# Six slots instead of eight in the ring of gathered expert rows of a two-layer diffusion backbone

## The chip, the cores and the metric

The kernel runs on one core of one Trainium2 chip. The metric is device time in microseconds of one execution; a shown time is the median of several runs. Engines are named as in the profile: PE (TensorE), DVE (VectorE), ACT (ScalarE), POOL (GpSimd) and SP (SyncE), the last of which only issues transfers here.

## The reference

Two layers over 256 latent tokens and 256 context tokens of width 1024, all in float32. Each layer has a mixer (pooling, attention, a matrix memory) and behind it a feed-forward block that retrieves experts. This block is what the change touches:

```python
def block(hb):                                   # 128 tokens x 1024
    q = (hb @ w_q).reshape(P, PEER_HEADS, 2, PEER_DKEY // 2)
    s = jnp.einsum('phcd,hcnd->phcn', q, subkeys)
    top_v, top_i = lax.top_k(s, PEER_TOPK)       # 16 of 128, twice per head
    cand = top_v[:, :, 0, :, None] + top_v[:, :, 1, None, :]
    best, flat = lax.top_k(cand.reshape(P, PEER_HEADS, PEER_TOPK * PEER_TOPK), PEER_TOPK)
    ...
    expert = i1 * PEER_KEYS + i2                 # 8 heads x 16 = 128 experts per token
    g = jax.nn.softmax(best, axis=-1)
    a = jax.nn.gelu(jnp.einsum('pd,phkd->phk', hb, u_tab[expert]), approximate=False)
    return jnp.einsum('phk,phkd->pd', g * a, v_tab[expert])
```

Every token so reads 128 rows of u (1024 numbers each) and 128 rows of v. The context stream goes through this block in the first layer only.

## The kernel before, in words

The host lays u and v side by side, so one expert is one row of 2048 numbers, 8 KB. Tokens are taken in tiles of 128, one token per partition: four tiles in layer 0 (`TILES[0]`, context first), two in layer 1. For each tile there are 128 gathers, one for each of a token's 128 experts; a gather fetches one row for every partition, 1 MB in all, into a slot of the ring `ring`, which lies in the buffer `regA`. Gathers are numbered m = 0 to 511 in layer 0 and 0 to 255 in layer 1. `RING` (L65) is the number of slots. The trace shows these engines at work on gather m:

- POOL, `gather` (L377 to L387): waits for the indices of its group of 16 (`idx_ready`), and from m = RING on for value m - RING (`v_used`, L385), then issues the indirect DMA of L386. It does nothing else in this stage.
- DVE, `dot` (L1096): waits for the landing (one semaphore per slot, `landed`), multiplies the u half with the tokens' rows and sums up (L1104). Between dots it does a piece of the top-k search for heads that come later (`retrieve`, L1080).
- ACT, `gated` (L722): Gelu of the dot (L728), times the gate (L729), and from it a 128 x 128 diagonal matrix (L732). The diagonals have a ring of their own, of eight (`DIAGS`).
- PE, `values` (L1506): the diagonal times the v half of the slot, added into the two PSUM banks `acc` (L1513, four matmul instructions in the profile), then `v_used`.

Each engine works in the order in which its instructions are written. DVE, ACT and PE count in groups of 32 experts (`QUAD`), four to a tile. PE is written two experts behind (`BEHIND`), and does a piece of other work (`aside`, L1537) ahead of each value: the queries and scores of heads to come (L1461, L1480), in the last tile of layer 0 also the modulation of layer 1 (L1524). SP streams weight tiles of 1 MB for those through a ring of four, on another DMA queue.

A tile's sum has to leave `acc` before the next tile's first value may write there. ACT copies it in `sums_out` (L734, the copy is L739), and PE waits for `y_ready` ahead of that first value. In ACT's order the copy stands behind the first four experts of the next tile (L774):

```python
for n in range(QUAD):
    gated(Q, n)
    ...
    if n == 3 and r == 0 and i:
        sums_out(i - 1)
```

At the start of a layer the first gathers go out as soon as the first head's indices are there, while DVE still searches for the second head and ACT has not made a diagonal. At the end of a layer nothing is left to fetch; the next layer needs the last tile's result.

Of the kernel before, what the change touches and what calls it, by code (L numbers as in the profile page):

```python
# [61 lines left out]
PQ_TILES = HC * PDK // WT  # L62
LAYER_TILES = ADA_TILES + IN_TILES + OUT_TILES + PQ_TILES

RING = 8  # L65
DIAGS = 8
QUAD = 32
QUADS = P // QUAD
# [9 lines left out]
def gather_at(l, m):  # L78

    return P * FIRST[l] + m  # L80
# [35 lines left out]
def build(nc, x_in, c_in, par_in, con_in, w_in, uq_in, ukv_in, pw_in, sk_in, uv_tabs, out):  # L116
    with ExitStack() as ctx:
# [3 lines left out]
        def sem(name):  # L121
            return ctx.enter_context(nc.semaphore(name))

        def signal(name, first, second=None):
            return Signal(ctx, nc, name, first, first if second is None else second)
# [26 lines left out]
        def shaped(reg, off, a, b=None, c=None):  # L152
            if b is None:
                return reg[:, off:off + a]
            if c is None:
                return reg[:, off:off + a * b].rearrange("p (a b) -> p a b", a=a)
            return reg[:, off:off + a * b * c].rearrange("p (a b c) -> p a b c", a=a, b=b)

        ring = shaped(regA, 0, RING, 2 * D)
        diag = shaped(sqreg, 0, DIAGS, P)  # L160
# [154 lines left out]
        x_done = signal("x_done", *NT)  # L315
        landed = [sem(f"landed{i}") for i in range(RING)]
        s_out = sem("s_out")
# [27 lines left out]
        def _(g):  # L345
# [31 lines left out]
            def gather(l, m):  # L377

                at = gather_at(l, m)
                s = at % RING  # L380
                i, k = divmod(m, SLOTS)
                if m % PTOP == 0:
                    g.wait_ge(idx_ready.sem, idx_ready.at(l, m // PTOP + 1))
                if m >= RING:
                    g.wait_ge(v_used.sem, v_used.at(l, m - RING + 1))  # L385
                g.indirect_dma_start(ring[:, s, :], None, uv_tabs[l],  # L386
# [398 lines left out]
        def _(v):  # L785
# [26 lines left out]
            for l in range(DEPTH):  # L812
# [283 lines left out]
                def dot(Q, n):  # L1096

                    at = gather_at(l, Q * QUAD + n)
                    s = at % RING
                    i = Q // QUADS  # L1100
# [576 lines left out]
```

## Time and profile before

| | us |
|---|---|
| median of 3 runs | 2941.03 (2937.72 to 2944.94) |
| profiled execution, span from first to last instruction | 2932.5 |
| median less that span | 8.5 |
| PE busy | 2492.6 (85%) |
| DVE busy | 1624.7 (55%) |
| ACT busy | 1064.4 (36%) |
| POOL busy | 843.4 (29%) |
| chain that ended last: gathers | 44% |
| chain that ended last: PE, all lines | 40% |

The page gives the profiled execution's own time as its span alone; what lies around the span is read from the difference to the median. Layer 0's experts run from 540 to 1938 us, layer 1's from 2263 to 2918; the rest is the mixers. The page's 40 slices are 73.3 us each, and its line GB/s is what all DMA engines of the core moved in a slice. A timeline shows one instruction per row, at its end in brackets the idle time of its engine ahead of it and who ended that. The DMA share of a window is the mean busy share of the 16 DMA engines; it may read 1.01 or 1.02 when they are full.

### The profile page before, as it was taken

The page shows a single profiled execution, that of the slowest core. Times are in us where ns is not written, and L with a number is a line of the kernel's source. Part 1 is how long each engine was busy: PE and PEld are TensorE (multiplying, and loading weights), DVE is VectorE, ACT ScalarE, POOL GpSimd, SP SyncE. Part 2 cuts the span into 40 slices and gives each one's busy share as a digit, 9 for nine tenths or more (in the row PEclk, how much of TensorE's full clock was granted, in tenths as well). Part 3 has the DMA queues.
Part 4 walks back from the last instruction along what each step waited for, and adds up shares of the span by engine and source line. Part 5 has one row for each costly group of instructions (what it writes and reads, how often), then busy time and mean ns, then how long its engine had stood idle before and what let it go on. Part 6 is the DMA issues. An engine that isn't in the chain of part 4 may idle for free.

```text
span 2932.5 us, 23875 instructions
## 1 busy us (share of the span) xinstructions
PE 2492.6 (85%) x7216; PEld 1140.0 (39%) x7216; DVE 1624.7 (55%) x3860; ACT 1064.4 (36%) x3055; POOL 843.4 (29%) x796
## 2 busy tenths in 40 slices
PE   7998889898777789899778988979789998777777
PEld 2453553644222244344222323335457543222222
DVE  1042551666667766666666655431553676667764
ACT  2132440343433344433433333332441444343333
POOL 0100000244434443344333433310000444444342
PEclk9999979999999999999999999999899999999999
DMA  6233002699999999999999999942003999999998
GB/s 254 83 116 115 30 1 72 278 421 421 421 421 397 421 421 421 389 422 421 421 421 392 421 421 421 421 174 83 21 1 138 422 421 421 421 392 421 421 421 331
DMA packets 127313, 918.88 MB, mean 313 GB/s; under 512 B 14160, under 2 KB 15440, under 8 KB 15696
## 3 DMA queue, kind: packets, MB, share of 16 engines
q0 software_dynamic: 110592, 805.36, 66.3%
q1 hardware_dynamic: 15152, 102.69, 9.2%
q10 hardware_dynamic: 1440, 9.32, 0.8%
q8 instruction: 57, 0.93, 0.1%
q14 instruction: 72, 0.59, 0.1%
HBM read 916.25 MB, written 1.05 MB: 313 GB/s over the span
## 4 chain that ended last, share of the span: by engine, by line
DMA 44%; PE 40%; ACT 7%; DVE 6%; issue 3%; POOL 0%; ACTq 0%; SPq 0%; POOLq 0%; PEldq 0%; DVEq 0%
DMA regA<-uv_dram,idx 44%; PE bank L1513 14%; PE bank L1238 5%; PE bank L1436 3%; DVE regA L1104 3%; PE bank L1461 3%; PE bank L1202 2%; PE bank L1524 2%; PE bank L1248 1%; PE bank L1179 1%; PE bank L1358 1%; ACT sqreg L732 1%; PE bank L1394 1%; PE bank L1165 1%; PE bank L1298 1%
## 5 line engine op out<-in xcount | busy, mean ns | idle before, releaser
L1513 PE MATMUL bank<-regA,sqreg 128*128 128x512 f32 x3072 | 1509.2, 617 | 308.2 <-ACT sqreg L732 265.6
L386 POOL DMA_INDIRECT regA<-uv_dram,idx x768 | 820.8, 1069 | 1931.9 <-PE bank L1513 1134.7
L1104 DVE SCALAR_TENSOR_TENSOR regA<-regA,regB 128x1024 f32<-128x1024 f32 x768 | 941.4, 1226 | 700.9 <-DMA regA<-uv_dram,idx 699.9
L1513 PEld LDWEIGHTS bank<-regA,sqreg 128*128 128x128 f32 x3072 | 535.1, 190 | 1108.6 <-ACT sqreg L732 651.0
L728 ACT ACTIVATE regB<-regB 128x1 f32<-128x1 f32 x768 | 155.5, 202 | 1150.9 <-DVE regA L1104 1150.5
L732 ACT ACTIVATE sqreg<-con,regB 128x128 f32<-128x128 f32 x768 | 308.3, 401 | 25.2
L729 ACT ACTIVATE regB<-regB 128x1 f32<-128x1 f32 x768 | 226.2, 295 | 25.0
L1461 PE MATMUL bank<-hT,wring 128*128 128x256 f32 x768 | 214.9, 389 | 11.3 <-ACT hT L686 11.3
L1461 PEld LDWEIGHTS bank<-hT,wring 128*128 128x128 f32 x768 | 148.1, 196 | 141.1 <-issue 130.9
L1238 PE MATMUL bank<-hT,wring 128*128 128x512 f32 (+2 forms) x384 | 147.9, 543 | 12.5 <-ACT hT L426 9.4
L1238 PEld LDWEIGHTS bank<-hT,wring 128*128 128x128 f32 (+1 forms) x384 | 71.1, 191 | 88.5 <-issue 77.7
L1524 PE MATMUL bank<-wring,cS 128*2 128x256 f32 x384 | 99.2, 381 | 0.0
L1436 PE MATMUL bank<-hT,wring 128*128 128x512 f32 (+1 forms) x256 | 89.7, 512 | 3.4 <-PE bank L1436 1.9
L832 DVE SCALAR_TENSOR_TENSOR regA<-regA 8x512 f32<-8x512 f32 x2 | 1.4, 679 | 163.2 <-ACT regA L506 163.2
L1436 PEld LDWEIGHTS bank<-hT,wring 128*128 128x128 f32 x256 | 51.0, 202 | 41.7 <-issue 37.8
L605 ACT ACTIVATE regA<-bank,asm 128x512 f32<-128x512 f32 (+1 forms) x48 | 29.5, 614 | 102.0 <-DVE asm L903 101.0
L871 DVE TENSOR_REDUCE rowss<-regA 128x16 f32<-128x1536 f32 (+1 forms) x8 | 12.4, 1553 | 96.8 <-ACT regA L566 96.8
L1104 DVE DVE_READ_ACCUMULATOR regA<-regA,regB 128x1 f32 x768 | 63.6, 83 | 0.0
L1202 PE MATMUL bank<-wring,cS 128*2 128x256 f32 x256 | 60.2, 396 | 0.1
L997 DVE SCALAR_TENSOR_TENSOR xT<-bank,modT,xT 128x256 f32<-128x256 f32 x24 | 10.9, 481 | 86.1 <-PE bank L1436 86.1
L1358 PE MATMUL bank<-regA 128*64 128x128 f32 x320 | 52.5, 314 | 6.7 <-DVE hT L915 6.6
L1524 PEld LDWEIGHTS bank<-wring,cS 128*2 128x2 f32 x384 | 24.7, 83 | 83.6 <-issue 58.4
(206 smaller groups left out, 1867.6 us busy)
## 6 DMA issues: line engine op xcount, KB each, us to landing
wring<-w_dram SPq DMA_DIRECT2D x96, 1024.0 KB, 6.9
regA<-uv_dram,idx POOLq DMA_INDIRECT x768, 15.3
mlaw<-uq_dram ACTq DMA_DIRECT2D x2, 1152.0 KB, 8.5
xT<-x_dram ACTq DMA_DIRECT2D x1, 2048.0 KB, 12.4
mlaw<-ukv_dram ACTq DMA_DIRECT2D x2, 1024.0 KB, 9.3
subk<-sk_dram ACTq DMA_DIRECT2D x2, 1024.0 KB, 4.8
out_dram<-xT SPq DMA_DIRECT2D x1, 1024.0 KB, 4.8
con<-con_dram SPq DMA_DIRECT2D x1, 937.0 KB, 5.0
```

The source lines that it names most:

```text
L386: g.indirect_dma_start(ring[:, s, :], None, uv_tabs[l], bass.IndirectOffsetOnAxis(idx[:, i % 2, k:k + 1], 0)).then_inc(landed[s], 16)
L728: link(a.activation(gact[:, n:n + 1], araw[:, Q % 2, n:n + 1], ACT.Gelu))
L729: link(a.activation(coef[:, n:n + 1], gact[:, n:n + 1], ACT.Copy, scale=wts[:, Q % 2, n:n + 1]))
L732: a.activation(diag[:, m % DIAGS, :], ident, ACT.Copy, scale=coef[:, n:n + 1]).then_inc(diag_ready.sem, 1)
L1104: v.scalar_tensor_tensor(out=ring[:, s, 0:D], in0=ring[:, s, 0:D], scalar=1.0, in1=hrow[:, i % 2, :], op0=ALU.mult, op1=ALU.mult, accum_ou ...
L1202: mm = p.matmul(ps[6][0:2, f * WT:(f + 1) * WT], cS[:, k, :], wt[:, k, :], start=(k == 0), stop=(k == KC - 1))
L1238: mm = p.matmul(dst[0:m, 0:n], wt[:, k, o:o + m], hT[:, k, 0:n], start=(k == 0), stop=(k == KC - 1))
L1358: mm = p.matmul(ps[3][64 * f:64 * f + 64, 0:P], vrow[:, j, h * VD:(h + 1) * VD], pt[:, i % 2, j, :], start=(j == js[0]), stop=(j == 3))
L1436: mm = p.matmul(ps[4 + b % 2][:, 0:c1], wt[:, k, (b % 2) * P:(b % 2 + 1) * P], hT[:, k, 0:c1], start=(k == 0), stop=(k == KC - 1))
L1461: mm = p.matmul(ps[q % 2][:, 0:SEQ], wt[:, k, (q % 2) * P:(q % 2 + 1) * P], hT[:, k, s * SEQ:(s + 1) * SEQ], start=(k == 0), stop=(k == KC ...
L1513: mm = p.matmul(acc[:, f * 512:f * 512 + 512], diag[:, m % DIAGS, :], ring[:, s, D + f * 512:D + f * 512 + 512], start=(m % P == 0), stop= ...
L1524: mm = p.matmul(ps[j % 2][0:2, 0:WT], cS[:, k, :], wring[:, slot % WSLOTS, k, :], start=(k == 0), stop=(k == KC - 1))
```

## The change

```diff
-RING = 8
+RING = 6
```

`RING` sets the number of slots of `ring`, the number of landing semaphores, the slot and the count that each engine looks at for gather m, and the value for which POOL waits. The ring's memory is part of `regA`, whose size stays. `DIAGS` stays at 8, as do all orders.

Only POOL's waits differ. These are its instructions at the start of layer 0's gathers, with what each waits for; a row stands for as many as its x says, and `v_used` is the wait for an earlier value:

```order
 L372 TENSOR_TENSOR regA<-regA 128x2x256 [waits gp_step]
 L386 DMA regA<-uv_dram,idx 128x2048 [waits gp_step,idx_ready,x_mid]
-L386 DMA regA<-uv_dram,idx 128x2048 x7
-L386 DMA regA<-uv_dram,idx 128x2048 [waits v_used] x8
+L386 DMA regA<-uv_dram,idx 128x2048 x5
+L386 DMA regA<-uv_dram,idx 128x2048 [waits v_used] x10
 L386 DMA regA<-uv_dram,idx 128x2048 [waits v_used,idx_ready]
 L386 DMA regA<-uv_dram,idx 128x2048 [waits v_used] x15
```

Of the first 16 gathers seven used to follow the first without a wait on a value, now five do. Layer 1 has the same difference, and there is no other on any engine.

## Rows read from the trace of the kernel before

**Rows 1.** The page: DMA rate in the 40 slices; the costliest groups.
```profile
GB/s 254 83 116 115 30 1 72 278 421 421 421 421 397 421 421 421 389 422 421 421 421 392 421 421 421 421 174 83 21 1 138 422 421 421 421 392 421 421 421 331
...
L1513 PE MATMUL bank<-regA,sqreg 128*128 128x512 f32 x3072 | 1509.2, 617 | 308.2 <-ACT sqreg L732 265.6
L386 POOL DMA_INDIRECT regA<-uv_dram,idx x768 | 820.8, 1069 | 1931.9 <-PE bank L1513 1134.7
L1104 DVE SCALAR_TENSOR_TENSOR regA<-regA,regB 128x1024 f32<-128x1024 f32 x768 | 941.4, 1226 | 700.9 <-DMA regA<-uv_dram,idx 699.9
```

**Rows 2.** Chain of waits from 1008 to 1032 us: start us, us, what.
```profile
1008.54 2.00 PE bank L1513 x4
...
1010.79 15.31 DMA regA<-uv_dram,idx
...
1026.13 1.24 DVE regA L1104 x2
...
1028.41 2.00 PE bank L1513 x4
```

**Rows 3.** The instructions of line L386: transfers from issue to landing.
```profile
DMA to landing us min/median/max: 5.4/15.3/21.4
```

**Rows 4.** Timeline of POOL, 879 to 899: start us, us, engine, line, what, [idle before, releaser].
```profile
879.50 1.13 POOL L386 DMA_INDIRECT regA<-uv_dram,idx  x1 [2.88 <-PE bank L1513]
...
885.62 0.94 POOL L386 DMA_INDIRECT regA<-uv_dram,idx  x1 [1.26 <-PE bank L1513]
898.27 0.94 POOL L386 DMA_INDIRECT regA<-uv_dram,idx  x1 [11.71 <-PE bank L1513]
```

**Rows 5.** Timeline of ACT, 890 to 896.
```profile
893.16 1.00 ACT L739 ACTIVATE regB<-bank 128x1024 f32<-128x1024 f32 x1
```

**Rows 6.** Timeline of PE, 886 to 896.
```profile
894.22 2.07 PE L1513 MATMUL bank<-regA,sqreg 128*128 128x512 f32 x2 [8.87 <-ACT regB L739]
```

**Rows 7.** Timeline of DVE, 898 to 908: dots of gathers 134, 135, 136 and 137.
```profile
898.45 1.23 DVE L1104 SCALAR_TENSOR_TENSOR regA<-regA,regB 128x1024 f32<-128x1024 f32 x1
...
900.91 1.23 DVE L1104 SCALAR_TENSOR_TENSOR regA<-regA,regB 128x1024 f32<-128x1024 f32 x1 [0.32 <-DMA regA<-uv_dram,idx]
...
903.74 1.22 DVE L1104 SCALAR_TENSOR_TENSOR regA<-regA,regB 128x1024 f32<-128x1024 f32 x1 [1.00 <-DMA regA<-uv_dram,idx]
...
907.50 1.22 DVE L1104 SCALAR_TENSOR_TENSOR regA<-regA,regB 128x1024 f32<-128x1024 f32 x1 [1.92 <-DMA regA<-uv_dram,idx]
```

**Rows 8.** Windows: stretch, length, busy time of each engine, PE clock, DMA share, GB/s.
```profile
560.00:575.00 15.00, 14.90 (x37) 7.79 (x38) 11.40 (x30) 7.13 (x26) 6.30 (x6) 0.89 1.02 424
896.00:902.00 6.00, 6.00 (x13) 2.63 (x12) 5.58 (x15) 1.80 (x6) 2.15 (x3) 0.84 0.54 190
1240.00:1276.00 36.00, 36.00 (x113) 19.91 (x112) 23.75 (x64) 12.78 (x43) 18.70 (x17) 1.00 1.00 409
1572.00:1640.00 68.00, 68.00 (x201) 24.51 (x200) 37.47 (x90) 20.49 (x69) 26.22 (x25) 1.00 1.00 409
```

**Rows 9.** Timeline of POOL: first gather after each other tile boundary.
```profile
1232.63 0.94 POOL L386 DMA_INDIRECT regA<-uv_dram,idx  x1 [13.57 <-PE bank L1513]
...
1568.79 0.94 POOL L386 DMA_INDIRECT regA<-uv_dram,idx  x1 [10.19 <-PE bank L1513]
...
2612.04 0.94 POOL L386 DMA_INDIRECT regA<-uv_dram,idx  x1 [11.52 <-PE bank L1513]
```

**Rows 10.** Timeline of POOL: the ninth gather of layer 0 and of layer 1.
```profile
563.98 1.05 POOL L386 DMA_INDIRECT regA<-uv_dram,idx  x1 [14.02 <-PE bank L1513]
...
2287.14 0.94 POOL L386 DMA_INDIRECT regA<-uv_dram,idx  x1 [13.92 <-PE bank L1513]
```

**Rows 11.** Timeline of DVE: the seventh dot of layer 0 and of layer 1.
```profile
567.96 1.22 DVE L1104 SCALAR_TENSOR_TENSOR regA<-regA,regB 128x1024 f32<-128x1024 f32 x1
...
2290.43 1.23 DVE L1104 SCALAR_TENSOR_TENSOR regA<-regA,regB 128x1024 f32<-128x1024 f32 x1
```

## Prediction

> **What bounds the kernel now.** I began with the page's slices and its costliest groups [rows 1]. The GB/s line stands at 421 or 422 in every slice of the two expert stages but a few, four of them (389 to 397) inside a stage. The pair of lines below it says who waits for whom: the gathers of L386 sit before PE's L1513 for 1134.7 us and the dots of L1104 sit before the gathers for 699.9 us, so nothing but the transfers is full. A gather moves 128 rows of 8 KB, 1.049 MB, and at 421 GB/s that is **2.49 us**. 768 of them are 1912 us of a span of 2932.5. As long as the DMA engines never run dry, how many slots are in flight does not matter. The question is therefore where they run dry now, and where they will.
>
> The chain of waits in an ordinary stretch [rows 2] shows a slot's whole turn: issued at 1010.79, it lands after 15.31, then come the dot (L1104), three small steps of ACT and 2.00 us of PE, and at 1030.41 the slot is free. That is 19.6 us, and with the reissue it is eight periods of 2.49, 19.9. After the landing the slot spends 1030.41 - 1026.10 = 4.3 us. The rest is the flight, and most of a flight is queueing: the shortest of all 768 took 5.4 us where the median is 15.3 [rows 3]. So a slot needs 4.3 + 5.4 = **9.7 us** per turn and is given 19.9. The ring of eight can take a delay of some 10 us without an idle DMA engine.
>
> One delay is longer. After the last value of a token tile PE may not overwrite the accumulator until ACT has copied it (L739), and in ACT's written order this copy stands behind the fourth expert of the next tile (L774). Gather 135 (counted from 0 as in the code; a tile has 128) is issued at 885.62, gather 136 only at 898.27, with 11.71 us of waiting [rows 4]. PE stands still until 894.22 [rows 6], because the copy, 1.00 us, starts at 893.16 [rows 5]. The engines run dry: from 896 to 902 the DMA share is 0.54 [rows 8]. The same pause stands at the other three tile boundaries [rows 9]: 13.57, 10.19 and 11.52 us of waiting ahead of the reissue. Behind these four nothing is ever made up, since the stages on either side are at 421.
>
> **The change.** No instruction is added or removed. In each layer the seventh and eighth gather get a wait, and from then on gather m waits for value m-6 instead of m-8. Behind the waiting gather on POOL stand only more gathers, so nothing else is held up there. SP's weight tiles have their own queue.
>
> *Ordinary stretches.* The turn shrinks to six periods, 14.9 us, against 9.7 needed; 5.2 us of slack are left, and the flight should fall from 15.3 to some 10.3. Each gather is issued two periods later and still lands when the queue gets to it. Ordinary lateness is far smaller: one of the larger waits is the 2.88 at 879.50 [rows 4], with 1.13 of issue 4.0 us for a gather instead of 2.49, 1.5 late. Cost **0**, covered by that slack; were the cover gone, it would be the third rival below.
>
> *The four pauses.* What ends a pause is the landing of experts 0 to 3 of the next tile, the copy and one value at half the speed (two matmuls in 2.07 us at 894.22 [rows 6], where four took 2.00 in [rows 2]). None of it moves with the ring: those gathers are issued before the pause with six slots too. So the reissue comes at 898.27 as before, but it is now gather 134 and not 136. In the trace gather 136 lands 5.47 later, at 903.74, where the dot starts after a wait [rows 7]; 134 had its dot at 898.45. Now 134 will land at 903.74: 5.3 us later. For gather 135 it is 907.50 against 900.91, 6.6 us. Once the restart is over the shift is what two gathers take on a full queue, 2 x 2.49 = 4.98. As the engines already run dry today, none of that is cover; all of it is new idle time. I take the 4.98, since the later gathers keep it to the end of the stage: 4 x 4.98 = **19.9 us**. Bounds: nothing where PE and not the DMA is behind (second rival), 6.6 at the most.
>
> *The two starts.* The first gathers are issued at once, then POOL waits for the first value: until 563.98 in layer 0 and until 2287.14 in layer 1 [rows 10]. Here the queue is not dry today. With six slots the gather issued at 563.98 is the seventh, and it lands no sooner than 563.98 + 5.4 = 569.4, where its dot now starts at 567.96 [rows 11]: +1.4. In layer 1 2287.14 + 5.4 = 2292.5 against 2290.43: +2.1. Sum **3.5 us**. The weight of this term is the 5.4, the smallest flight on an empty queue. The Trainium skill (DMA: Bandwidth & Descriptors, section on the anatomy of one DMA) puts such a transfer at about 2.0 us plus its bytes at 436 GB/s, an estimate of 4.4 us here. By that figure the two starts would cost 0.4 + 1.1 us and the whole sum would be 21.4. The trace has 5.4 and decides.
>
> *The end of a layer.* The last gathers land one after another from a shorter queue, shifted by the sum. The work behind the last landing is the same: 0.
>
> **The sum** is 19.9 + 3.5 = 23.4 us on a span of 2932.5, which makes 2955.9. The median of the three runs is 2941.03, 8.5 us above the span, which is launch and end around the program and doesn't change: **2964.4 us**.
>
> **The rivals.**
>
> *Six are plenty (no change).* A sum over the ordinary turn (9.7 needed, 14.9 given) says that nothing is lost anywhere. The Trainium skill (Trainium Kernel Development and Optimization, best practices) asks for double buffering to overlap transfers with work, and by it six are three times what is needed. The place that decides is the pause: the rival holds if the pauses are shorter than the slack, 5.2 us. Against it stand pauses of 10 to 14 us and the share of 0.54. It gives 2941, at most the 3.5 of the starts more. Chance 0.06.
>
> *Half absorbed.* After the pauses at 1232 and 1568 PE has no idle time at all: 36.00 of 36 us and 68.00 of 68 [rows 8]. If PE were what is behind there, two of the four shifts would vanish under its backlog, and the change would cost 23.4 - 10.0 = 13.4: 2954.4. Against it: the DMA share is 1.00 in both windows, and what the queue has not moved stays to be moved. Chance 0.10.
>
> *Slack too small.* If lateness adds up at the end of each group of 32 experts, where ACT also computes exponentials with their table loads and PE the scores, the 5.2 us may not do. There are 24 such groups; with the 1.5 us by which the late reissue of 879.50 overran [rows 4] uncovered in each, 24 x 1.5 = 36 us come on top: 3000. Against it: 1.5 is under a third of the slack, a second late one would have to follow before the queue has recovered, and from 560 to 575, where POOL has waited 14.02 us [rows 10] and the queue is as short as it will be with six, the share is 1.02 [rows 8]. Chance 0.10.
>
> *The other side: a shorter queue moves faster.* In the first 15 us of values in layer 0, with fewer gathers waiting, the engines moved 424 GB/s [rows 8] and not 421. Over 1912 us of gathers 0.7% give 13.6 us back, +9.8 and 2950.8. From 424.2 GB/s on the result is within 0.3%, from 426.2 no slower than before, and above 428 it would be faster by over 0.3%. For it speaks one window; against it that a share of 1.02 against 1.01 may be the edges of a short window. Chance 0.05.
>
> That the change doesn't do what it says is as good as excluded: slots, semaphores and the wait all come from the one constant.
>
> **How the numbers follow.** My forecast has 0.69. The likeliest case gives 2964.4. The runs shown spread from 3.3 us below the median to 3.9 above, and the bounds of its terms are 3.5 less (starts free) and 6.4 more (four times 6.6). The range takes in the absorbed case and the first point of the faster queue below, and stops short of the third rival: **2950 to 2981**; outside are the third rival (0.10), the first (0.06) and part of the last. What a measurement of this kernel can tell from no change is about 0.3%, 8.8 us. Faster by more: 0.02, of the last rival. Within: 0.08, the first rival and the rest of the last. Slower by more: 0.90.
>
> **What would show it.** Right: the median flight is near 10.3 us; ordinary slices stay at 421 while the slices with a tile boundary fall by some 5 us of transfer each; the wait ahead of the reissue at a boundary stays at 10 to 14 us and still ends some 4 us after PE resumes, but it is gather 134 that stands behind it; it lands at about its reissue + 5.5; the dots of L1104 wait some 20 us more in all, in four places. Wrong: ordinary slices under 421 (third rival), or at 424 (last), or the distance between the dots of one tile and the next grown at the first and last boundary of the four only (second), or nowhere (first).

## The result and the profile after

| | before | six slots |
|---|---|---|
| median of 4 runs, us | 2940.91 (2937.72 to 2944.94) | 2964.91 (2959.31 to 2970.70) |
| ratio, 95% interval | | 1.0079 (1.0063 to 1.0095) |
| profiled execution: span | 2932.5 | 2963.1 |
| layer 0's experts, first gather issued to last dot | 1397.9 | 1415.6 |
| layer 1's experts, the same | 654.8 | 661.7 |

The change costs 24.0 us. From the page of the changed kernel, the span, the rate in the 40 slices and two of the costliest groups:

```profile
span 2963.1 us, 23875 instructions
...
GB/s 256 79 114 115 27 1 71 260 421 421 420 420 374 421 421 419 367 420 421 421 415 372 421 421 421 421 186 85 19 1 140 395 421 421 421 373 421 421 421 335
...
L386 POOL DMA_INDIRECT regA<-uv_dram,idx x768 | 822.8, 1071 | 1971.4 <-PE bank L1513 1197.3
L1104 DVE SCALAR_TENSOR_TENSOR regA<-regA,regB 128x1024 f32<-128x1024 f32 x768 | 940.9, 1225 | 726.3 <-DMA regA<-uv_dram,idx 725.2
```

Against [rows 1] the ordinary slices have kept 420 or 421 GB/s, but for one of 415. The four that hold a tile boundary have fallen, from 397, 389, 392 and 392 to 374, 367, 372 and 373, and the slice in which layer 1's gathers start from 422 to 395. POOL waits 1197.3 us for values where it waited 1134.7, the dots wait 725.2 us for gathers where they waited 699.9.

The chain in an ordinary stretch (start, us, what):

```profile
1001.03 10.35 DMA regA<-uv_dram,idx
...
1013.69 2.00 PE bank L1513 x4
...
1015.95 10.35 DMA regA<-uv_dram,idx
```

A gather's flight is 10.35 us where it was 15.31 [rows 2], the rest of the turn is as before, and the engines stay full: the shorter ring has only taken queueing away. Over all 768 gathers the median from a gather's issue to the start of its dot is 10.4 us, where it was 15.4. Then the first tile boundary, on POOL (start, us, and in brackets the idle time ahead):

```profile
894.05 0.93 POOL L386 DMA_INDIRECT regA<-uv_dram,idx  x1 [1.26 <-PE bank L1513]
906.65 0.93 POOL L386 DMA_INDIRECT regA<-uv_dram,idx  x1 [11.66 <-PE bank L1513]
```

POOL again waits 11.66 us, as in [rows 4]. But what it issues at 906.65 is now gather 134 and not 136. On DVE, the dots of gathers 133, 134 and 135:

```profile
904.35 1.23 DVE L1104 SCALAR_TENSOR_TENSOR regA<-regA,regB 128x1024 f32<-128x1024 f32 x1 [0.33 <-DMA regA<-uv_dram,idx]
...
911.99 1.23 DVE L1104 SCALAR_TENSOR_TENSOR regA<-regA,regB 128x1024 f32<-128x1024 f32 x1 [5.15 <-DMA regA<-uv_dram,idx]
...
914.56 1.23 DVE L1104 SCALAR_TENSOR_TENSOR regA<-regA,regB 128x1024 f32<-128x1024 f32 x1 [0.31 <-DMA regA<-uv_dram,idx]
```

Gather 134's dot starts 5.34 us after its issue, and DVE has waited 5.15 us for it; in [rows 7] it came with no wait. The same in windows (stretch, length, busy time of each engine, PE clock, DMA share, GB/s), an ordinary one and the four pauses:

```profile
640.00:760.00 120.00, 106.33 (x280) 47.10 (x278) 79.98 (x200) 47.40 (x152) 47.98 (x46) 1.00 1.01 421
901.00:908.00 7.00, 5.40 (x7) 2.28 (x8) 4.78 (x13) 3.31 (x9) 0.93 (x1) 0.50 0.12 50
1238.00:1247.00 9.00, 5.81 (x9) 2.88 (x10) 6.33 (x17) 3.61 (x10) 0.94 (x1) 0.56 0.16 62
1582.00:1589.00 7.00, 5.81 (x11) 1.93 (x12) 4.54 (x12) 1.94 (x6) 0.94 (x1) 0.62 0.10 27
2633.00:2640.00 7.00, 5.56 (x8) 2.42 (x9) 4.61 (x13) 3.15 (x9) 0.94 (x1) 0.60 0.09 39
```

The ordinary window has a share of 1.01 and 421 GB/s. In each pause the engines are now nearly still for 7 to 9 us, 0.09 to 0.16, where [rows 8] had 0.54 over 6 us. Narrower windows show what the means hide. This is the emptiest microsecond of the first pause in the kernel before:

```profile
898.70:899.70 1.00, 1.00 (x4) 0.52 (x3) 1.00 (x4) 0.00 (x0) 0.51 (x1) 1.00 0.06 25
```

And these are 4 us of the same pause with six slots:

```profile
903.90:907.90 4.00, 4.00 (x6) 1.39 (x6) 2.57 (x8) 1.13 (x4) 0.93 (x1) 0.50 0.00 0
```

A share of 0.06 is one DMA engine of sixteen. Worked out from the transfers of 512 bytes and more in the two traces, the kernel before has at least one of its sixteen engines at work all through its pauses, with gathers or, at the third pause, with weight tiles (0.01 us without any, in all four together). With six slots no engine works for 4.4, 4.1, 4.4 and 4.4 us.

Last the start of layer 0, on POOL, and two windows behind it:

```profile
568.14 1.07 POOL L386 DMA_INDIRECT regA<-uv_dram,idx  x1 [16.75 <-PE bank L1513]
571.46 0.93 POOL L386 DMA_INDIRECT regA<-uv_dram,idx  x1 [2.25 <-PE bank L1513]
...
615.01 0.94 POOL L386 DMA_INDIRECT regA<-uv_dram,idx  x1 [5.65 <-PE bank L1513]
```

```profile
563.00:575.00 12.00, 10.91 (x22) 5.43 (x23) 7.61 (x20) 5.12 (x19) 2.94 (x3) 0.72 0.76 277
605.00:625.00 20.00, 17.01 (x43) 8.29 (x42) 14.56 (x38) 7.12 (x25) 8.16 (x7) 0.91 1.01 421
```

The seventh gather goes out at 568.14, 24.0 us after the first (544.1), as the ninth did before. What the prediction did not have stands behind it: the next gather goes out 3.3 us later and not 2.1, and from 563 to 575 the DMA share is 0.76, where [rows 8] had 1.02 from 560 to 575. PE's granted clock is 0.72 there and was 0.89; what part of the delay that is, was not separated. At 615.01 POOL waits 5.65 us once more, but the share around it is 1.01, so this wait is covered and costs nothing.

### The profile page after: what moved, and what is told of

The parts are those of the page before. It is cut to its first block, busy times and chain, and to the rows that moved or that the text cites. A ratio compares the mean times of both kernels' runs of the same rounds, so it can differ in the third digit from the quotient of the medians.

```text
span 2963.1 us, 23875 instructions
## 1 busy us (share of the span) xinstructions
PE 2511.6 (85%) x7216; PEld 1143.9 (39%) x7216; DVE 1623.4 (55%) x3860; ACT 1065.1 (36%) x3055; POOL 845.4 (29%) x796
## 4 chain that ended last, share of the span: by engine, by line
PE 44%; DMA 36%; ACT 9%; DVE 6%; issue 4%; POOL 0%; ACTq 0%; SPq 0%; PEldq 0%; DVEq 0%; POOLq 0%
DMA regA<-uv_dram,idx 36%; PE bank L1513 17%; PE bank L1238 5%; DVE regA L1104 4%; PE bank L1436 3%; PE bank L1524 2%; PE bank L1461 2%; PE bank L1202 2%; ACT sqreg L732 2%; PE bank L1248 1%; PE bank L1179 1%; PE bank L1358 1%; ACT regB L729 1%; PE bank L1394 1%; PE bank L1165 1%
## 5 line engine op out<-in xcount | busy, mean ns | idle before, releaser
L386 POOL DMA_INDIRECT regA<-uv_dram,idx x768 | 822.8, 1071 | 1971.4 <-PE bank L1513 1197.3
L1104 DVE SCALAR_TENSOR_TENSOR regA<-regA,regB 128x1024 f32<-128x1024 f32 x768 | 940.9, 1225 | 726.3 <-DMA regA<-uv_dram,idx 725.2
L1461 PE MATMUL bank<-hT,wring 128*128 128x256 f32 x768 | 215.4, 389 | 11.4 <-ACT hT L686 11.3
L871 DVE TENSOR_REDUCE rowss<-regA 128x16 f32<-128x1536 f32 (+1 forms) x8 | 12.4, 1553 | 97.4 <-ACT regA L566 97.2
L1338 PE MATMUL bank<-regA 96*128 96x512 f32 (+1 forms) x96 | 57.3, 690 | 1.0 <-ACT regA L581 1.0
L997 DVE SCALAR_TENSOR_TENSOR xT<-bank,modT,xT 128x256 f32<-128x256 f32 x24 | 10.9, 480 | 85.1 <-PE bank L1436 85.1
```

Source lines behind the costliest of these rows:

```text
L386: g.indirect_dma_start(ring[:, s, :], None, uv_tabs[l], bass.IndirectOffsetOnAxis(idx[:, i % 2, k:k + 1], 0)).then_inc(landed[s], 16)
L1104: v.scalar_tensor_tensor(out=ring[:, s, 0:D], in0=ring[:, s, 0:D], scalar=1.0, in1=hrow[:, i % 2, :], op0=ALU.mult, op1=ALU.mult, accum_ou ...
L1461: mm = p.matmul(ps[q % 2][:, 0:SEQ], wt[:, k, (q % 2) * P:(q % 2 + 1) * P], hT[:, k, s * SEQ:(s + 1) * SEQ], start=(k == 0), stop=(k == KC ...
```

## The experiments

The executions of one kernel differ by 10 us and more, so each kernel is also read by its profile: the two expert stages, from the first gather's issue to the last dot, and within them the **starts** (dot 0 to dot 24 of each layer), the **pauses** (40 gathers around each tile boundary in dots 120 to 160, 248 to 300, 376 to 430, and 120 to 160 of layer 1; the middle two are 52 and 54 gathers long) and the rest. The differences of stages, starts and pauses below are against the profile of the kernel before in the first row, unless another is named. All in us, worked out from the start times of gathers and dots:

| kernel | stages | starts | pauses | time less the kernel before beside it |
|---|---|---|---|---|
| before | 2052.7 | 129.5 | 503.5 | |
| before, again | 2049.7 | 129.6 | 504.7 | -0.3 |
| six slots | 2077.3 | 138.0 | 521.3 | +24.0 |
| six slots, again | 2077.9 | 136.8 | 522.5 | +20.0 |
| 12 tight gathers | 2073.8 | 136.6 | 520.2 | +20.0 |
| tight elsewhere | 2050.8 | 129.6 | 503.4 | +0.3 |
| 4 tight gathers | 2058.0 | 135.4 | 504.0 | +10.6 |
| early copy, eight | 2046.6 | 129.7 | 496.2 | -1.4 |
| early copy, seven | 2047.8 | 132.4 | 496.5 | -3.0 |
| early copy, six | 2052.6 | 137.3 | 496.4 | +2.0 |
| third copy, six | 2064.3 | 136.9 | 511.6 | +16.7 |
| seven slots | 2064.1 | 131.6 | 512.9 | +19.4 |
| five slots | 2159.3 | | | +99.1 |
| four slots | 2501.5 | | | +462.0 |

The kernel before has medians of 2941.14, 2937.64 and 2943.20 in three series of runs on three chips. Each time is compared with the median of its own series, which stands beside it below.

**Is it only the pauses and starts?** The first kernel keeps eight slots and lets only the seventh and eighth gather of each tile wait as in a ring of six:

```diff
-                if m >= RING:
-                    g.wait_ge(v_used.sem, v_used.at(l, m - RING + 1))
+                depth = 6 if m % P in (6, 7) else 8
+                if m >= depth:
+                    g.wait_ge(v_used.sem, v_used.at(l, m - depth + 1))
```

> Eight slots, but gathers 6 and 7 of every tile (12 of 768) wait as if there were six. Theory (the ring's depth costs only where values pause): these 12 waits bring the whole loss, +21 to +27 us against the kernel before. Rival (the shallow queue costs something everywhere, third rival of the prediction): 12 waits bring a small part, under +8 us.

Measured: 2961.17 against 2941.14, +20.0 and so 1.0 under the range given, ratio 1.0083 (1.0060 to 1.0105), stages +21.1 of the changed kernel's 24.6. Twelve waits of 768 bring nearly all of it. The counterpart is tight everywhere else:

```diff
+                depth = 8 if m % P < 40 else 6
```

> Eight slots; the first 40 gathers of every tile wait as with eight slots, the other 88 as if there were six. Theory: ordinary stretches have slack for it, so 0 to +4 us against the kernel before, with the median flight near 10.4 us. Rival (shallow queue costs everywhere): most of the +24 us.

Measured: 2941.48 against 2941.14, ratio 1.0003 (0.9990 to 1.0016), stages -1.9. 528 gathers with six slots' wait cost nothing that can be measured; the stages of the kernel before repeat only within 3 us, so up to that much could hide. The median from issue to dot is 10.9 us, so these waits did shorten the queue. The two together settle where the loss arises. The starts alone:

```diff
+                depth = 6 if m in (6, 7) else 8
```

> Eight slots; only gathers 6 and 7 of each layer (4 of 768) wait as with six. Theory: the two starts alone, +3.5 by the prediction, +6 to +8 by the profile of the changed kernel (dots late by 4.4 and 2.6 us more than before the start).

Measured: stages +5.3, starts +5.9, pauses unchanged; the prediction's 3.5 is too little, and the second figure of the expectation a little too much. The time is 2948.25 against 2937.64, ratio 1.0033 (1.0020 to 1.0046), +10.6 us and twice the stages' difference. What is left of it does not lie in the expert stages. This kernel's profile has its first gather at 548.3 us and that of the kernel before at 540.1, with the same code ahead of it; see the two kernels run again, below.

**The length of the pause.** If the loss at a boundary is the pause less the slack, a shorter pause must take it away. ACT's copy goes behind the first expert of the next tile:

```diff
-                        if n == 3 and r == 0 and i:
+                        if n == 0 and r == 0 and i:
                             sums_out(i - 1)
```

First with eight slots:

> Eight slots; ACT copies the finished sums after the first expert of the next tile, not the fourth. Theory: each of the four pauses ends three landings, about 7.5 us, earlier, before the ring of eight has run dry, so the 13 us that the DMA engines idle there in the kernel before (2.9, 4.0, 2.8, 3.6) come back: -9 to -14 us. Rival (what is behind after the pauses is PE): the two pauses of layer 0 that PE leaves without idle time give nothing, -5 to -7 us.

Measured: 2939.71 against 2941.14, ratio 0.9996 (0.9983 to 1.0009); stages -6.1, pauses -7.3. The theory's -9 to -14 missed. The stages' figure lies in the rival's -5 to -7, but the rival's mechanism does not: all four pauses became shorter, by 1.6, 1.9, 2.6 and 1.2 us, and the two behind which PE has no idle time, the second and third, by the most. The pause itself went as expected. POOL at the first boundary, where the wait for gather 136 was 11.71:

```profile
889.05 0.94 POOL L386 DMA_INDIRECT regA<-uv_dram,idx  x1 [1.26 <-PE bank L1513]
892.58 1.43 POOL L386 DMA_INDIRECT regA<-uv_dram,idx  x1 [2.59 <-PE bank L1513]
```

The wait is 2.59 us, and the window behind it is full. These are windows of that kernel, the first one at the boundary, the other two at the end of layer 0:

```profile
896.00:904.00 8.00, 6.49 (x18) 2.64 (x18) 6.85 (x21) 3.22 (x11) 2.85 (x4) 1.00 1.01 422
1925.00:1930.00 5.00, 3.25 (x8) 0.93 (x6) 2.47 (x4) 1.36 (x5) 0.00 (x0) 1.00 0.47 197
1930.00:1935.00 5.00, 4.02 (x9) 1.35 (x8) 2.47 (x4) 1.84 (x8) 0.00 (x0) 1.00 0.06 26
```

Yet only 6 to 7 us came back, not the 9 to 14 that I took from the idle share of all engines (2.9, 4.0, 2.8 and 3.6 us, the windows' missing share summed up at each pause of the kernel before). The last two windows hint at why. From 1925 to 1930 the mean share is 0.47, from 1930 to 1935 it is 0.06, 26 GB/s, one sixteenth of 421. Still the dots of the last gathers follow one another like this:

```profile
1928.23 1.23 DVE L1104 SCALAR_TENSOR_TENSOR regA<-regA,regB 128x1024 f32<-128x1024 f32 x1 [1.21 <-DMA regA<-uv_dram,idx]
...
1930.70 1.23 DVE L1104 SCALAR_TENSOR_TENSOR regA<-regA,regB 128x1024 f32<-128x1024 f32 x1 [1.23 <-DMA regA<-uv_dram,idx]
...
1933.16 1.23 DVE L1104 SCALAR_TENSOR_TENSOR regA<-regA,regB 128x1024 f32<-128x1024 f32 x1 [1.23 <-DMA regA<-uv_dram,idx]
...
1935.62 1.23 DVE L1104 SCALAR_TENSOR_TENSOR regA<-regA,regB 128x1024 f32<-128x1024 f32 x1 [1.22 <-DMA regA<-uv_dram,idx]
```

They come 2.46 to 2.47 us apart, the pace of a full queue. So fifteen of the sixteen DMA engines had done their part of the last gathers, and one was behind by several us; a gather has landed when the last engine's rows have. The kernel before ends layer 0 less unevenly, its last dot at 1938.0:

```profile
1925.00:1930.00 5.00, 1.98 (x4) 0.68 (x4) 1.91 (x4) 1.41 (x6) 0.00 (x0) 1.00 1.01 419
1930.00:1935.00 5.00, 3.97 (x8) 1.35 (x8) 2.47 (x4) 1.82 (x7) 0.00 (x0) 1.00 0.83 342
```

So with the early copy a part of the idle time seems only to have moved from the pauses to the end of the layer. Idle time at a pause would then be mostly that of the engines that are ahead, and what counts would be the idle time of the one behind. The Trainium skill (DMA: Bandwidth & Descriptors, latency and other measured facts) says that two of the sixteen engines, 7 and 15, are usually slower; the trace shows one sixteenth of the rate and not whose it is. I ran nothing that separates the engines, so this reading of the missing gain is argued and not shown. Two things do not fit it as it stands. In the pauses of the kernel before some engine was always at work, so if one and the same engine were behind throughout, shorter pauses would have given nothing, and they gave 7 us. And six slots with the early copy, below, have the same short pauses with hardly a tail: 0.59 and then 0.01 in the last windows of layer 0 (1940 to 1945 and 1945 to 1950, last dot at 1946.4). Where the missing 6 us went stays open.

With six slots and the early copy:

> Six slots and the early copy. Theory: the pause is shorter than or about as long as the slack of six slots (5.2 us), so of the 20 us that the four pauses cost at most a few are left, and the 4 to 8 us of the two starts stay: -10 to 0 us against the kernel before, +2 to +10 against eight slots with the early copy. Rival (six slots are too few everywhere): still about +20 against eight slots with the early copy.

Measured: 2943.15 against 2941.14, +2.0 and so just outside the -10 to 0, ratio 1.0006 (0.9992 to 1.0021); stages 2052.6, the same as the kernel before and 6.0 above eight slots with the same copy, all of it in the starts (137.3 against 129.7). The pauses are as short as with eight, and the window at the boundary is full:

```profile
904.00:912.00 8.00, 6.38 (x13) 2.03 (x12) 6.50 (x20) 3.22 (x11) 3.34 (x5) 1.00 1.01 424
```

The step between is to copy after the third expert (`n == 2`), with six slots:

> Six slots, copy after the third expert of the next tile: each pause one landing (2.49 us) shorter than in the changed kernel. Theory (loss at a pause = its length less the slack): 4 x 2.49 = 10 us less, stages 2066 to 2069. Rival (it is enough that the copy is late at all, or the restart costs a fixed amount): no change, 2077; or nearly all gone as with the copy after the first expert, 2053.

Measured: pauses 511.6, which is 9.7 less than the 521.3 of six slots with the copy after the fourth, for 4 x 2.49 expected; stages 2064.3, a little under the range given. The time is 2959.88 against 2943.20, ratio 1.0059 (1.0039 to 1.0079). One landing less of pause is worth one period at each boundary. The time in which no DMA engine works fell from 17.4 to 6.5 us in the four pauses. Seven slots with the early copy:

> Seven slots, copy after the first expert. Theory: the pauses are covered, and of the ring's depth only the starts are left, half of what six slots cost: stages 2047 to 2050 (2046.6 with eight, 2052.6 with six). Rival (depth costs per slot at every pause even so): +11 on 2046.6.

Measured: stages 2047.8, starts +2.9; 2940.21 against 2943.20, ratio 0.9981 (0.9966 to 0.9996). It is the only kernel here whose interval lies under 1, by little, and its stages are only 1.9 and 4.9 us under those of the two profiles of the kernel before. What it shows safely is that this kernel is no slower.

**The number of slots.** Seven:

> Seven slots. Theory: one slot less costs one period of 2.49 us at each of the four pauses and nothing or up to 2 us at each start: +10 to +13 us. Rival (a threshold between eight and six): either 0 or all of +24.

Measured: stages +11.4 (pauses +9.4, starts +2.1), as the theory has it; no DMA engine works for 2.0, 2.0, 1.9 and 2.5 us in the four pauses. The time is 2957.07 against 2937.64, +19.4, ratio 1.0067 (1.0054 to 1.0079), outside the range and 8 us more than the stages say; the profile of seven slots has its first gather at 550.9, 10.8 later than that of the kernel before. Five:

> Five slots: a turn has 12.4 us for 9.7 us of need, slack 2.7. Theory: ordinary stretches still mostly fed; four pauses x 7.5 = 30, two starts 8 to 14, and late values in ordinary stretches begin to show: +38 to +60 us. Rival (queue starves everywhere already): over +100.

Measured: 3036.78, ratio 1.0341 (1.0323 to 1.0359), stages +106.6. The time is +99.1. The theory's 38 to 60 missed by far. The rival's "over +100" is met by the stages and missed by 0.9 in the time, and its mechanism is what the profile shows: ordinary stretches are no longer fed, as two windows of layer 0 show in which seven and six slots have 421 GB/s:

```profile
650.00:750.00 100.00, 86.19 (x221) 40.18 (x221) 62.19 (x157) 37.06 (x118) 38.21 (x35) 0.95 0.99 401
750.00:850.00 100.00, 78.87 (x165) 28.51 (x164) 69.52 (x170) 38.45 (x121) 40.94 (x39) 0.98 0.99 405
```

Four:

> Four slots: a turn has 9.96 us for 9.7 us of need. Theory: here the slack is gone, every late value costs its lateness; pauses 40, starts 15, and 710 ordinary gathers each 0.2 to 0.5 us late: +180 to +400 us, with ordinary windows under 421 GB/s for the first time. If only pauses mattered: +55.

Measured: 3399.66, ratio 1.1569 (1.1538 to 1.1600), stages +448.8, above the range given. Its windows in the same places:

```profile
650.00:750.00 100.00, 77.82 (x203) 35.82 (x204) 54.78 (x136) 31.36 (x105) 32.45 (x32) 0.98 0.93 347
750.00:850.00 100.00, 69.71 (x148) 26.48 (x146) 55.43 (x137) 32.83 (x104) 32.95 (x32) 0.93 0.91 343
```

Its chain of waits shows flights in an ordinary stretch with so short a queue:

```profile
1609.00 5.46 DMA regA<-uv_dram,idx
...
1619.03 7.89 DMA regA<-uv_dram,idx
...
1633.01 7.96 DMA regA<-uv_dram,idx
```

The median from issue to dot is 7.8 us with four slots and 8.3 with five; 5.4 is the shortest of all there too.

**Both kernels again.** The kernel before:

> The kernel before, once more. Theory: the two expert stages, each from its first gather's issue to its last dot, take 1397.9 + 654.8 = 2052.7 us again within 1 us, and what differs between executions (2931 to 2946) lies ahead of layer 0's first gather (540.1 in the first profile, up to 551 in other kernels' profiles, with the same instructions there). Rival (the scatter is in the expert stages): the stages differ by several us.

Measured: 2942.91 against 2943.20, ratio 0.9993 (0.9977 to 1.0009). The stages took 2049.7, which is 3.0 less and not within 1. But the part ahead of layer 0's first gather took 547.6 and not 540.1, with the same kernel, and the mixer of layer 1, between the two stages, 331.6 and not 325.2. Ahead of the first gather the window that differs most is 400 to 450, in the mixer; of the first profile and of the second, and the first gather of the second:

```profile
400.00:450.00 50.00, 40.96 (x155) 26.45 (x153) 21.07 (x61) 15.63 (x45) 0.00 (x0) 0.66 0.00 0
```

```profile
400.00:450.00 50.00, 42.45 (x148) 28.92 (x147) 21.77 (x64) 16.18 (x46) 0.00 (x0) 0.53 0.00 0
```

```profile
547.59 1.11 POOL L386 DMA_INDIRECT regA<-uv_dram,idx  x1 [461.06 <-DVE idx L1070]
```

PE was granted 0.66 of its full clock in the one and 0.53 in the other. All profiles of the series have their first gather between 540.0 and 550.9, though the code ahead of it is the same in each. So executions of one kernel part in the mixers, by 7.5 and 6.4 us between these two profiles; that the clock is the cause was not tested.

The changed kernel:

> The changed kernel, once more: stages 1415.6 + 661.7 = 2077.3 us within 1 us, 24.6 over the kernel before; time +20 to +28.

Measured: 2963.18 against 2943.20, +20.0, the lower edge of the range, ratio 1.0067 (1.0045 to 1.0090); stages 2077.9, within 1 us of the first profile, but 28.2 and not 24.6 above the kernel before of the same series; pauses +17.8, exactly as in the first pair.

## Why the prediction was right, and which of its terms were not

*What bounds the kernel, and where the change must cost.* Right. The kernel with 12 tight gathers and its counterpart show that the loss is made at the four pauses and two starts, and elsewhere at most what the stages' scatter of 3 us hides. That ordinary stretches have room for six slots was right too: full windows, a median of 10.4 us from issue to dot where a flight of 10.3 was forecast.

*The four pauses, 4 x 4.98 = 19.9 us.* They measured 17.8 in both pairs of profiles, 4.5 each: +4.6, +5.4, +3.3 and +4.5 in the first pair. In the second pair they are +5.4, +4.4, +4.1 and +3.9. None vanishes, and the two behind which PE has no idle time, the second and third, are not apart from the others; the rival that two of the four would vanish has nothing for it. The term was a little too large because the prediction took the share of 0.54 for engines that run dry, "none of that is cover". The share is a mean: with eight slots at least one engine was at work all through. With six there are 17.4 us in which none is, 4.1 to 4.4 at each pause for two periods of 4.98, so some half a microsecond at each was cover after all. The mechanism, a pause that six slots don't cover, stands by the third and the first copy, which take away 9.7 us and all of it, and by the time without any working DMA engine, which follows the cost from kernel to kernel: 17.4 us for pauses 17.8 longer with six slots, 8.4 for 9.4 with seven, 6.5 for 8.1 with six and the third copy, none with the early copies.

*The two starts, 1.4 + 2.1 = 3.5 us.* This term was mis-sized: the starts are +8.5 (+7.2 in the second pair). The prediction counted the flight of the seventh gather alone and took the queue for recovered from then on. For the seventh dot it was nearly right: counted from the first gather's issue it starts 2.0 us later than before in layer 0 and 2.4 in layer 1, for 1.4 and 2.1 forecast. But the queue had not recovered: from 563 to 575 its share is 0.76, by the eleventh dot the delay is 3.4 and 3.3 us, by the 25th 4.2 and 4.2. The kernel with four tight gathers, in which only the seventh and eighth wait longer, measures +5.9; the rest comes with the later gathers waiting too. Another 1.7 us comes back in the ordinary stretches, for which the prediction had nothing. So the sum of 24.6 in the stages for 23.4 forecast is one term 2.1 too large, one 5.0 too small, and those 1.7.

*The 8.5 us around the span.* Wrong as put. Launch and end take 1.8 us: the profiled execution of the changed kernel took 2964.92 for a span of 2963.1. The other 6.7 were scatter: with these 1.8 us the profiled execution of the kernel before took 2934.3, less than any of its four runs shown. The span of the changed kernel grew by 30.6, and not by 23.4, for the same reason: its first gather came 4.0 us later and the mixer of layer 1 took 327.4 instead of 325.2. The forecast of 2964.4 for the median came out 0.5 under the measurement because the 8.5 stands on both sides and drops out of the difference, and because the errors of the pauses, the starts and the ordinary stretches nearly cancel. That closeness is luck: run again, the same two kernels differed by 20.0 us.

*The rivals.* "Six are plenty" fell by the pauses, and the faster queue by the 420 and 421 GB/s of the ordinary slices. "Slack too small" is not true of six slots, but it is of five. There my need of 9.7 us per turn left 2.7 of 12.4, and the windows show 401 and 405 GB/s. The 9.7 was too small for an ordinary turn: it took the shortest of all 768 flights, 5.4, for what a short queue gives, where the median from issue to dot is 8.3 us with five slots and still 7.8 with four. With 7.8 + 4.3 a turn needs some 12.1 us, an estimate, which six slots' 14.9 cover and five slots' 12.4 hardly do. How much of those 7.8 us is the transfer itself, how much waiting behind others, and what late values add was not separated, so the cause of the loss with five slots stays open.

## What to carry to other kernels

As long as the ordinary turn is fed, which here ended between six slots and five, the depth of a ring on a saturated queue is not paid by the average turn but by the longest stretch in which no slot is released: find those few stretches in the trace, compare their length with the slots times the period, and price each slot less at one period per stretch (measured here: 2.4 us at each pause for one slot, 4.5 for two, at a period of 2.49). For the need of an ordinary turn the shortest flight of a trace is too hopeful a figure: by it five slots would still have been fed. Starts of a stage count as such stretches, and need the recovery behind them added. Where slots are scarce, shorten the pause instead: moving one copy from behind the fourth expert to behind the first brought six slots back to the stages' time of the kernel before, and with it seven slots were no slower than the kernel before with its eight.

## What the runs showed of the hardware that was not expected

At the end of a stage one sixteenth of the DMA rate, 26 GB/s, was left for some 5 us while gathers still landed 2.46 us apart. Idle time read from the mean share overstated what filling it was worth: 13 us gave back 7. What did follow the cost of a shorter ring was the time in which none of the sixteen engines worked: 0.01 us in the four pauses with eight slots, 8.4 with seven, 17.4 with six.

The same instructions ahead of the experts took between 540.0 and 550.9 us, with PE's granted clock between 0.53 and 0.66 from 400 to 450, and the mixer of layer 1 between 324.5 and 331.6. The five profiles with 0.66 have their first gather at 540.0 to 540.8, the six with 0.53 at 547.6 to 550.9; the two go together, and no run shows which is the cause. A difference of some us between two medians of five runs can come from there; the stages' own times repeat within 3.
